# Moving the third input segment's first activations to their first use, on two engines

**Profiler page.** How to read it: one execution, slowest core, us unless ns; L and a number is a source line. 1 busy time by engine, 2 the same in 40 slices (tenths; PEclk the granted TensorE clock), 3 DMA queues, 4 the chain that set the end, 5 groups by cost and what they waited for, 6 DMA issues and landing times.

```text
span 2445.0 us, 49380 instructions; the slowest of 8 cores (2440.1 to 2445.0 us)
## 1 busy us (share of the span) xinstructions
PE 2358.0 (96%) x15840; PEld 1529.8 (63%) x15840; DVE 1826.2 (75%) x3634; ACT 1340.6 (55%) x2495; POOL 190.6 (8%) x357
## 2 busy tenths in 40 slices
PE   2899999999999999999999999999999999999997
PEld 1556666666666666666665666666666566666664
DVE  4687779887887787987678755887667875588756
ACT  4334656895533565797443334588533334468844
POOL 0110000000001000010001001000000100100000
PEclk9999999999999999999999999999999999999998
DMA  8837884574636784575494535345316253644413
GB/s 241 153 62 141 197 189 78 112 166 88 112 53 122 167 206 94 87 147 112 91 176 101 105 70 96 63 75 89 70 20 111 39 101 71 112 70 79 78 18 71
DMA packets 79724, 258.69 MB, mean 106 GB/s; under 512 B 9072, under 2 KB 21360, under 8 KB 79472
## 3 DMA queue, kind: packets, MB, share of 16 engines
q0 software_dynamic: 45792, 166.22, 41.4%
q1 hardware_dynamic: 33680, 89.31, 11.7%
HBM read 409.05 MB, written 12.65 MB: 172 GB/s over the span
## 4 chain that ended last, share of the span: by engine, by line
PE 85%; DVE 4%; ACT 4%; issue 3%; DMA 2%; SPq 1%; DVEq 0%; ACTq 0%; POOL 0%; POOLq 0%
PE PS L509 85%; DMA xT<-xs 2%; ACT segs L769 2%; DVE segs L1020 1%; ACT L769 1%; SPq L1560 1%; DVE big L1020 1%; DVE xT L1017 0%; DVE xT L1020 0%; ACT hT L769 0%; ACT lns L769 0%; DMA wsl<-wstream 0%; DVE rows L1017 0%; DVEq L294 0%; DVE lns L1017 0%
## 5 line engine op out<-in xcount | busy, mean ns | idle before, releaser
L509 PE MATMUL PS<-hT,wsl 128*128 128x362 bf16 (+9 forms) x9312 | 1451.9, 311 | 56.6 <-ACT hT L769 44.2
L509 PEld LDWEIGHTS PS<-hT,wsl 128*128 128x128 bf16 x9312 | 903.4, 98 | 528.6 <-issue 66.8
L509 PE MATMUL PS<-big,wsl 128*128 128x298 bf16 (+6 forms) x3264 | 519.4, 311 | 0.0
L509 PEld LDWEIGHTS PS<-big,wsl 128*128 128x128 bf16 x3264 | 318.5, 98 | 162.9
L1020 DVE SCALAR_TENSOR_TENSOR segs<-segs,vecs_s 128x362 f32<-128x362 f32 (+5 forms) x528 | 305.3, 578 | 43.0 <-ACT segs L769 8.2
L769 ACT ACTIVATE segs<-PS,vecs_s 128x364 f32<-128x364 f32 (+14 forms) x456 | 247.5, 543 | 132.9 <-PE PS L509 96.5
L769 ACT ACTIVATE segs<-segs,vecs_s 128x298 f32<-128x298 f32 (+5 forms) x528 | 295.2, 580 | 43.1 <-DVE segs L1020 19.0
L1020 DVE SCALAR_TENSOR_TENSOR big<-PS,vecs_s,segs 128x362 bf16<-128x362 f32 (+13 forms) x444 | 252.4, 576 | 88.1 <-PE PS L509 62.5
L769 ACT ACTIVATE segs<-PS,hb 128x362 f32<-128x362 f32 (+6 forms) x288 | 155.7, 550 | 235.1 <-PE PS L509 203.5
L1489 POOL DMA_DIRECT2D wsl<-wstream x266 | 143.2, 539 | 1740.1 <-PE PS L509 1584.6
L1020 DVE SCALAR_TENSOR_TENSOR segs<-segs,PS 128x362 f32<-128x362 f32 (+6 forms) x192 | 97.7, 514 | 138.2 <-PE PS L509 103.0
(11 more groups left out here) (102 smaller groups left out, 1728.4 us busy)
## 6 DMA issues: line engine op xcount, KB each, us to landing
wsl<-wstream POOLq DMA_DIRECT2D x266, 512.0 KB, 8.5
rows<-wada SPq DMA_DIRECT2D x83, 512.0 KB, 6.6
rows<-wstream POOLq DMA_DIRECT2D x46, 512.0 KB, 7.9
big<-wada SPq DMA_DIRECT2D x13, 512.0 KB, 13.7
rows<-xs SPq DMA_DIRECT2D x8, 576.0 KB, 4.5
folded<-wsl SPq DMA_DIRECT2D x8, 512.0 KB, 10.9
wsl<-folded SPq DMA_DIRECT2D x8, 512.0 KB, 3.4
xT<-xs SPq DMA_DIRECT2D x2, 1448.0 KB, 33.7
```

What stands on the lines that cost most here:

```text
L509: return p.e.matmul(out, lhsT, rhs, start=start, stop=stop)
```

**Old kernel.**

| | before |
|---|---|
| measured time | 2448.36 us median of 3 (2447.64 to 2448.51) |
| profiled execution | span 2445.0 us on the slowest core, 2440.1 us on the fastest |
| PE busy | 2358.0 us (96%) |
| DVE busy | 1826.2 us (75%) |
| ACT busy | 1340.6 us (55%) |
| chain that ended last | PE 85%, DVE 4%, ACT 4%, issue 3%, DMA 2% |

**Computes.**

```python
ada = (c_act @ w_ada[l] + b_ada[l])[:, None, :]
sh1, sc1, gt1, sh2, sc2, gt2 = jnp.split(ada, 6, axis=-1)
h = x * (1.0 + sc1) + sh1
z = h @ w_in[l] + b_in[l]                       # (B, S, D_IN)
zb, zc, zx, zu, zv, zp, zg = jnp.split(z, split_points, axis=-1)
y_a = (zb * causal_dwconv(zc * zx, conv_a[l])) @ w_a_out[l]
y_b = spatial_gating(gelu(zu), gelu(zv), ln_v_g[l], ln_v_b[l], w_spatial[l], b_spatial[l]) @ w_b_out[l]
...
x = layer_norm(ALPHA * x + gt1 * (merged @ w_o[l]), ln1_g[l], ln1_b[l])
...
```

**Change tried.** For segment 2, ScalarE keeps the activations of the even channels and VectorE gets those of the odd channels; both are due after the zc group of chunk 3, segment 1, where before all eight were ScalarE's and due 4 us after the zb group of chunk 1, segment 0. TensorE's waits for the odd channels follow.

```diff
@@ h_ready
-                elif s == 0 and k >= H0_SPLIT:
+                elif (s == 0 and k >= H0_SPLIT) or (s == 2 and k % 2 == 1):
                     e.wait_ge("h0v", s, k)
@@ scalar_program
-            def h0_later(s):
+            def h0_third():
+                for c in range(0, 8, 2):
+                    yield T("zc", 0, 0, 3, 1) + 0.2 + 0.2 * c
+                    h0(2, c)
+
+            def h0_history():
                 for c in range(8):
-                    yield T("zb", 0, 0, 1, 0) + (4.0 if s == 2 else 20.0) + 0.5 * c
-                    h0(s, c)
+                    yield T("zb", 0, 0, 1, 0) + 20.0 + 0.5 * c
+                    h0(3, c)
...
-            chains = [start(), h0_later(2), h0_later(3), next_h0()]
+            chains = [start(), h0_third(), h0_history(), next_h0()]
@@ vector_program
+            def h0_third():
+                for c in range(1, 8, 2):
+                    yield T("zc", 0, 0, 3, 1) + 0.2 + 0.2 * (c - 1)
+                    lo, hi = XB[2]
+                    v.wait_ge("x0_2")
+                    v.wait_ge("der0", c)
+                    ts(hT[:, c, lo:hi], xT[:, c, lo:hi], der[:, 0, 0, c:c + 1], ALU.mult, der[:, 0, 1, c:c + 1], ALU.add).then_inc(*log.sig("h0v", 2, c))
...
-            chains = [start(), h0_second(), spatial_zero(0), spatial_zero(1), bias_free(0), bias_free(1)]
+            chains = [start(), h0_second(), h0_third(), spatial_zero(0), spatial_zero(1), bias_free(0), bias_free(1)]
```

**After the run.** Change in run time: -0.15%.

| | before | after |
|---|---|---|
| measured time, median | 2448.44 us (20 runs) | 2444.51 us (20 runs) |
| ratio, 95% interval | | 0.9985 (0.9978 to 0.9992) |
| profiled span, slowest core | 2445.0 us | 2442.3 us (2438.3 to 2442.4 over the cores) |

By these medians the kernel became 3.9 us faster, by the ratio 0.15%, or 3.7 us. In some runs one die runs at a lower clock and the time is longer: without them the medians are 2448.35 us (18 runs) and 2444.15 us (16 runs), 4.2 us apart, and such runs and cores are left out of all that follows.

The account below looks back on a forecast made before the run. TensorE, busy for 96% of the span, was taken to bound the kernel. Removing the stall saves 7.8 us, the new wait costs 1.3 us, so 6.5 us saved: 2442.0 us predicted, range 2438.8 to 2446.8.

Parts of the forecast that it names:

- the band that had got only 0.20: Whole kernel: the forecast's middle outcome, a time within 0.2% of before, given a chance of 0.20.
- the stall: Before 76.64 us, third segment's activations awaiting DMA: TensorE idles 6.49 us, then runs at lowered clock; removal saves 7.8 us.
- what comes back: At the third segment's first use: a shorter wait for eight activations, four each on ScalarE and VectorE, charged 1.3 us.
- That the stall comes from the place in the order: Near the start: early activations waiting 10.97 us for DMA hold up ScalarE's evictions, so TensorE runs out of PSUM banks.
- The rival, weights that can't come sooner: Value blocks, near 94 us: full DMA engines bring weights 6 to 8 us late, time stays about 2449 us; held unlikely.
- That the rest shifts with TensorE: After the stretch: work is only moved and the rest of the kernel shifts with TensorE, keeping the 6.5 us saved.

**Why the prediction was right or wrong.**

**The outcome.** Forecast were 2442.0 us (2438.8 to 2446.8) and a gain of 6.5 us, with 0.76 on a gain of over 4.9 us. Measured were 2444.51 us and 3.9 us, ratio 0.9985 (0.9978 to 0.9992). Direction and range hold; the size was 1.7 times too large, and the outcome lies in the band that had got only 0.20. Both terms of the forecast, 7.8 us for the stall and 1.3 us for what comes back, were too small, by 3.1 and 5.5 us on core 0. That the range held is in part luck, as the two errors offset each other.

**The main cause: a stall on a DMA is gone, and about six tenths of it came back as a wait directly ahead of the first use and as half clock behind it.** A kernel whose activations stand one step earlier ran the same matmuls, from the first of segment 1 to the first value block, in 33.12 us on core 0 without a wait. The kernel before took 43.98 us there, the changed one 39.88 us. So the old stall cost 10.9 us, and the new wait costs 6.8 us; the difference is 4.1 us. Over the cores the mean is 42.9 us before and 39.0 us after, 3.9 us less, and the measured gain is as large.

**That the stall comes from the place in the order: right.** The idle 6.49 us on the profiled core (6.78 us on core 0) were laid to ScalarE's evictions standing behind activations that waited for the DMA. With only the place put back, and the sharing kept, TensorE stalled 8.26 us on core 3 and the time was 2447.95 us against 2449.20 us before, within the interval. With the move alone, all eight activations on ScalarE, the stall was gone.

**What the stall cost: too small.** The prediction had 7.8 us: one wait of 6.5 and 1.3 for the clock. The 10.9 us of core 0 hold besides the 6.8 us wait three more waits of 0.92, 0.65 and 0.68 us for VectorE, which had to catch up, and 1.8 us that are left for the half clock. The prediction left these short waits out, though one of 0.79 us stood right behind the stall.

**What comes back: the step that failed.** It was put at 1.3 us, from four activations on each engine and 1.2 us of matmuls to cover them. It is 6.8 us on core 0, in three parts that were missed:

- The queue in front. VectorE started its four only at 80.61 us, 2.2 us after TensorE had run out of other matmuls (79.75 - 1.35 = 78.40 us on core 0). On ScalarE the history activations, not needed before the value block, were due in the same place: two stood ahead of the first, three more between the four. With the history put behind, the stretch shrank by 1.1 us on average; the median of the times, 2443.90 us on another chip, doesn't show that much.
- Eight matmuls that need eight activations in turn, so that TensorE stops again and again: 1.35, 1.15, 0.41 and 0.24 us, 3.15 us in all.
- The clock. No price at all had been put on it for the new wait. After these stops core 0 shows a granted clock of 0.50 (1.2 GHz) for 6.8 us; 18 matmuls ran in 4 us instead of 33. That is the other 3.6 us. Core 3 has 6.8 us of half clock as well; on the six other cores it is 3.4 us, and 1.9 to 2.5 us in place of the 3.6. "TensorE: Matmul & The Clock Gate" of the Trainium skill, section "What's actually happening", says that the clock is set by how busy TensorE has been recently, with a low state of 1.2 GHz; the trace agrees, as the 0.50 comes behind each series of stops, and on cores 0 to 5 never in the stretch of the kernel that had none.

**The sharing: undervalued.** It was only used to divide the work. With the move alone the kernel took 2447.55 us, a gain of 1.7 us instead of about 4. The eight activations then end 1.2 us later, and every core pays 6.8 us of half clock where most pay 3.4 us with sharing.

**The rival, weights that can't come sooner: not in this change, but next in line.** In the changed kernel TensorE waited 0.2 us for weights on the profiled core. When the new wait was taken away as well, with the activations one step earlier, TensorE reached the first value block 6.8 us sooner in the stretch of core 0 and waited 0.8 to 4.8 us for weights on cores 0 to 5; the median load took 14.9 to 18.8 us to land there instead of 8.9 to 12.8 us. So even with no wait at all on the activations the time fell by 7.1 us and not by the stall's 10.9. The first three of these loads wait for the third segment to land, and the core where they started last (77.36 us) waited longest for weights. "Trainium Kernel Development and Optimization" of the Trainium skill, section "Key Constraints", says that DMAs issued from the queues of SyncE, ScalarE and GpSimd all run on the same 16 DMA engines and interleave; the trace goes with that, with a DMA share of 0.98 to 1.09 in the changed kernel's windows from 80 to 104 us on core 0.

**That the rest shifts with TensorE: nearly.** Matched matmul by matmul, the cores were ahead by 1.3 to 7.2 us at 248 us of the span, 4.3 in the mean, and at the last matmul by 3.7. The spans of these two executions differ by only 2.3 us in the mean, as the piece from the last matmul to the end took 13.8 us before and 15.3 us after. It is one execution each; why that piece differs is open.

**What to carry to other kernels.**

Work that waits for a DMA must not stand ahead of evictions in an engine's order; but put directly ahead of its first use it makes the matmul engine wait for the queue in front of it, and then pay the clock as well. The place to look for is between: behind the landing, a step ahead of the use. Here a step of 3.5 us took TensorE's whole wait on the activations away, and the next limit, the weights, showed at once. When a stall is moved, price the new wait as the old one was priced: the queue in front on each engine, every stop of the first group, and the half clock after it.

**What the runs showed of the hardware.**

A series of four stops with 3.15 us of idle time cost core 0 another 3.6 us through the clock, more than the stops themselves; on the six cores with 3.4 us of half clock, stops of 3.3 to 3.6 us cost another 1.9 to 2.5 us. How long the clock stays at half isn't fixed by the program: with almost the same stops, two cores show 6.8 us and six show 3.4 us. With the move alone all eight show 6.8 us, and with the history behind all eight show 3.4 us.

The single stall before hit the cores unequally (3.37 to 7.37 us), as the third segment landed at other times on each: the activations that waited for it started between 71.16 us (core 7) and 76.10 us (core 5). The first wait on the kernel's own activations is equal to 0.02 us over the cores.
